# Low weight parts by accumulating GpSimd DMAs, and all row one-hots on VectorE, in one stage of a two-layer trunk

### Which function is being tuned?

```python
def peer_ffn(h, w_query, q_norm_peer, sub_keys_1, sub_keys_2, expert_u, expert_v):
    ...
    idx = jnp.take_along_axis(cand_i, top_pos, axis=-1)      # i1 * 128 + i2
    g = jax.nn.softmax(top_s, axis=-1)
    ...
    def block(args):
        hx, ix, gx = args
        u = jnp.take(expert_u, ix, axis=0)
        act = jax.nn.gelu(jnp.einsum('td,ted->te', hx, u))
        vv = jnp.take(expert_v, ix, axis=0)
        return jnp.einsum('te,ted->td', (gx * act).astype(vv.dtype), vv)
```

### What does the change do?

In the mix stage, the low parts are no longer made by VectorE. ScalarE writes the negated rounded tile (-hi) into the `lo` buffer, in a second pass over the raw tile; GpSimd then issues a DMA that adds the raw tile onto that buffer, 512 KB from on-chip memory to on-chip memory. Two such DMAs may be under way. A tile's low part counts as done when GpSimd has seen its DMA land, which it looks at after it has issued the next one. All row one-hots are made by VectorE in one operation for the 8 tokens of a step, beside the column one-hots; GpSimd and ScalarE make none. The row one-hots now hold 1 in place of 1/2^14, and the factor is applied where the outputs are copied at the end of the layer. VectorE waits for all low parts of the stage before it makes the first one of the next stage.

```diff
@@ gpsimd
-                wait_alone(pool, route_in, 8 * l + 2)
-                for quad in range(0, QUADS, 2):
-                    if quad >= 4:
-                        wait_alone(pool, hot_used, l * QUADS + (quad - 3))
-                    for r in range(4):
-                        t = quad * 4 + r
-                        e = nc.gpsimd.tensor_scalar(hot_slots[:, quad % 4 * 4 + r, :], iota, idx1T[:, t:t + 1],
-                                                    1.0 / GATE_UNIT, ALU.is_equal, ALU.mult)
-                    e.then_inc(hot_row[0], 1)
+                def added(n):
+
+                    wait_alone(pool, lo_added[n % 2], 16 * (l * (STEPS // 2) + n // 2 + 1))
+                    pool.sem_inc(lo_done, 1)
+
+                T0 = l * TILES + T_MIX + AHEAD
+                wait_alone(pool, lo_done, T0)
+                for n in range(STEPS):
+                    j = n + AHEAD
+                    pool.wait_ge(lo_base, l * STEPS + n + 1)
+                    pool.dma_start(lo[j % SPLIT][:, :], raw[j % RAW][:, :], accum_op=ALU.add).then_inc(lo_added[n % 2], 16)
+                    if n:
+                        added(n - 1)
+                added(STEPS - 1)
@@ scalar
-                act.wait_ge(route_in, 8 * l + 2)
-
-                def one_hot(quad):
-
-                    hots = hot_slots[:, quad % 4 * 4:quad % 4 * 4 + 4, :]
-                    if quad >= 4:
-                        act.wait_ge(hot_used, l * QUADS + (quad - 3))
-                    for r in range(4):
-                        e = nc.scalar.activation(hots[:, r, :], iota, ACT.Abs,
-                                                 bias=idx1T[:, quad * 4 + r:quad * 4 + r + 1], scale=-1.0)
-                    e.then_inc(hot_dist, 1)
-                    act.wait_ge(hot_dist, l * (QUADS // 2) + (quad // 2 + 1))
-                    nc.scalar.activation(hots, hots, ACT.Relu, bias=const[:, C_UNIT:C_UNIT + 1],
-                                         scale=-1.0 / GATE_UNIT).then_inc(hot_row[1], 1)
-
                 for j in range(4):
-                    if j == 2:
-                        one_hot(1)
                     early_group(EARLY // 4 - 1, j)
...
                 for n in range(STEPS):
                     head(L0 + (T_MIX + n + AHEAD), n + AHEAD)
+                    nc.scalar.activation(lo[(n + AHEAD) % SPLIT][:, :], raw[(n + AHEAD) % RAW][:, :], ACT.Copy, scale=-1.0)\
+                        .then_inc(lo_base, 1)
                     if n:
                         copy_g(n - 1)
                         activate(n - 1)
-                    if 2 * n + 3 < QUADS:
-                        one_hot(2 * n + 3)
@@ vector
-                def column_hots(n):
+                def one_hots(n):
 
                     if n >= 2:
                         dve.wait_ge(hot_used, l * QUADS + 2 * n - 2)
-                    return step(nc.vector.tensor_tensor(
-                        in_twos(hot_lo[:, n % 2, :, :]),
-                        iota.rearrange("p (i o) -> p i o", o=2).unsqueeze(1).to_broadcast([P, STEP_TOK, NKEYS // 2, 2]),
-                        tokens_of(idx2T, n), ALU.is_equal))
+                    numbers = iota.rearrange("p (i o) -> p i o", o=2).unsqueeze(1).to_broadcast([P, STEP_TOK, NKEYS // 2, 2])
+                    columns = step(nc.vector.tensor_tensor(in_twos(hot_lo[:, n % 2, :, :]), numbers, tokens_of(idx2T, n),
+                                                           ALU.is_equal))
+                    nc.vector.tensor_tensor(in_twos(hot_rows[:, n % 2, :, :]), numbers, tokens_of(idx1T, n), ALU.is_equal)
+                    return columns
...
                 for n in range(STEPS):
                     if 1 < n + 1 < STEPS:
-                        columns = column_hots(n + 1)
+                        columns = one_hots(n + 1)
                     if n:
                         times_g(n - 1)
                     if 1 < n + 1 < STEPS:
                         gated_hots(n + 1, columns)
-                    rest_of(L0 + (T_MIX + n + AHEAD), n + AHEAD)
                     if n:
                         times_act(n - 1)
...
+                dve.wait_ge(lo_done, L0 + T_DOWN + AHEAD)
                 with dve.Fori(0, LATE_AT // 4) as i:
                     for j in range(4):
                         down_group(i, j)
@@ tensor
-                    pe.wait_ge(hot_row[half], l * (QUADS // 2) + i * 4 + (j + 1))
                     for r in range(4):
                         out = wk[:, 2 + quad % 4, r * NKEYS:(r + 1) * NKEYS]
-                        rows = hot_slots[:, quad % 4 * 4 + r, :]
+                        rows = hot_rows[:, j % 2, half * 4 + r, :]
```

More of the change, by code:

```diff
@@ L106 @@
 C_ID, C_ONE, C_EPS, C_C, C_PICK = 0, 128, 256, 257, 257 + KC
-C_UNIT = 257 + KC + HEADS
-NCONST = C_UNIT + 1
+NCONST = 257 + KC + HEADS
 X_BLK, X_TRI, X_CM, X_BT = 0, 128, 256, 640
@@ L146, in trunk @@
         small = sb("small", [P, 96])
[L147 to L150, removed]
+        with nc.sbuf_tensor("routes", [P, SEQ], f32r) as routes:
+            pass
+        pairs = sb("pairs", [P, 4, SEQ, 2], f16)
+        idx1T, idx2T, gate_hi, gate_lo = (pairs[:, n, :, :] for n in range(4))
         iota = sb("iota", [P, NKEYS], f16)[:, :]
-        hot_slots = sb("hot_slots", [P, 16, NKEYS], f16)
+        hot_rows = sb("hot_rows", [P, 2, STEP_TOK, NKEYS], f16)
         ident = const[:, C_ID:C_ID + P]
@@ L191, in trunk @@
         ada_front = flat[:, 0:ADA_FIRST * 1024].rearrange("p (t c) -> p t c", t=ADA_FIRST)
-        ada_slot = [hot_slots[:, :, :].rearrange("p t i -> p (t i)").bitcast(f32),
+        ada_slot = [hot_rows[:, :, :, :].rearrange("p n t i -> p (n t i)").bitcast(f32),
                     projT[:, QA:QA + 4, :].rearrange("p k s -> p (k s)")]
@@ L338, in trunk @@
         hot_a = sem("hot_a")
-        hot_row = [sem("hot_row_even"), sem("hot_row_odd")]
         hot_used = sem("hot_used")
-        hot_dist = sem("hot_dist")
+        lo_base = sem("lo_base")
+        lo_added = [sem("lo_added_even"), sem("lo_added_odd")]
         g_times = sem("g_times")
@@ L856, in _ @@
                 act.wait_ge(f_half, l + 1)
-                nc.scalar.activation(ftok[:, 1, 0:512], wk[:, 4, :], ACT.Copy).then_inc(f_tok2, 1)
+                nc.scalar.activation(ftok[:, 1, 0:512], wk[:, 4, :], ACT.Copy, scale=1.0 / GATE_UNIT).then_inc(f_tok2, 1)
                 act.wait_ge(tile_done, L0 + TILES + SPLIT)
                 for b in range(2):
-                    nc.scalar.activation(ftok[:, b, 512:1024], wk[:, 3 + 2 * b, :], ACT.Copy).then_inc(f_tok2, 1)
+                    nc.scalar.activation(ftok[:, b, 512:1024], wk[:, 3 + 2 * b, :], ACT.Copy, scale=1.0 / GATE_UNIT)\
+                        .then_inc(f_tok2, 1)
                 if l + 1 < DEPTH:
@@ L1351, in _ @@
                     dve.wait_ge(route_tr, 6 * l + b + 1)
-                    nc.vector.tensor_copy(routes[:, b * P:(b + 1) * P], wk[:, b, 0:P]).then_inc(route_in, 1)
+                    nc.vector.tensor_copy(idx1T[:, b * P:(b + 1) * P, :], turned(0, b)).then_inc(route_in, 1)
                 for b in range(2):
@@ L1405, in _ @@
                 for n in range(2):
-                    columns = column_hots(n)
+                    columns = one_hots(n)
                     split_early(2)
@@ L1467, in _ @@
                 dve.wait_ge(f_half, l + 1)
-                nc.vector.tensor_copy(ftok[:, 0, 0:512], wk[:, 2, :]).then_inc(f_tok, 1)
+                nc.vector.tensor_scalar(ftok[:, 0, 0:512], wk[:, 2, :], 1.0 / GATE_UNIT, None, ALU.mult).then_inc(f_tok, 1)
                 for k in range(KC):
@@ L1977, in _lay_out @@
     const[:, C_EPS] = EPS
-    const[:, C_UNIT] = 1.0 / GATE_UNIT
     chunk = r // 64
```

### What does the profiler show before the change?

One profiled execution on the slowest core, in us unless ns is written; L12 is line 12 of the kernel. 1 busy time (PEld: TensorE's weight loads), 2 busy tenths in 40 slices (PEclk: granted clock), 3 DMA queues, 4 the chain that ended last, 5 costly groups with the idle time before them and its releaser, 6 DMA issues.

```text
span 2153.5 us, 42519 instructions
## 1 busy us (share of the span) xinstructions
PE 2114.2 (98%) x15008; PEld 1937.8 (90%) x15008; DVE 1659.5 (77%) x2943; ACT 1234.0 (57%) x2168; POOL 299.5 (14%) x298
## 2 busy tenths in 40 slices
PE   6999999999999999999999999999999999999999
PEld 5889999999999888888888899999999988888887
DVE  8787777889599856777577868788895997577765
ACT  4656575444588755445566565744445886544554
POOL 0210000000179500000002100000002992000000
PEclk8999999999999999999999999999999999999999
DMA  8466655555543457786554666455555334587764
GB/s 353 153 218 232 209 192 174 179 184 175 186 147 121 142 192 264 257 257 230 192 199 176 217 233 204 165 180 185 182 179 179 127 124 163 204 268 260 254 211 170
DMA packets 115438, 427.21 MB, mean 198 GB/s; under 512 B 12816, under 2 KB 13072, under 8 KB 113680
## 3 DMA queue, kind: packets, MB, share of 16 engines
q1 hardware_dynamic: 115344, 426.02, 57.9%
HBM read 424.92 MB, written 1.05 MB: 198 GB/s over the span
## 4 chain that ended last, share of the span: by engine, by line
PE 83%; DVE 14%; ACT 1%; DMA 1%; issue 0%; SPq 0%; ACTq 0%; DVEq 0%
PE pj L1486 16%; PE pj L1487 15%; PE pj L1488 15%; PE wk L1488 11%; PE wk L1486 11%; PE wk L1487 11%; DVE lo L878 4%; DVE arena L1394 3%; DVE hot_hi L1386 2%; DVE hot_lo L1377 2%; DVE hot_lo L1387 2%; PE wk L1616 1%; PE wk L1593 1%; DMA arena<-in_front 1%; PE wk L1609 1%; DVE arena L1401 1%
## 5 line engine op out<-in xcount | busy, mean ns | idle before, releaser
L878 DVE TENSOR_TENSOR lo<-raw,hi 128x1024 fp32r<-128x1024 f32 x683 | 842.9, 1236 | 413.7 <-ACT hi L501 409.7
L501 ACT ACTIVATE hi<-raw 128x1024 fp32r<-128x1024 f32 x683 | 720.6, 1056 | 409.5 <-PE wk L1488 341.4
L1486 PE MATMUL pj<-mov_hi,hi 128*128 128x256 f32 x3008 | 868.7, 289 | 11.6 <-DVE arena L1401 7.7
L1487 PE MATMUL pj<-mov_lo,hi 128*128 128x256 f32 x3008 | 850.5, 283 | 0.0
L1488 PE MATMUL pj<-mov_hi,lo 128*128 128x256 f32 x3008 | 850.1, 283 | 0.0
L1486 PEld LDWEIGHTS pj<-mov_hi,hi 128*128 128x128 f32 x3008 | 575.6, 191 | 28.8 <-DVE arena L1401 10.6
L1487 PEld LDWEIGHTS pj<-mov_lo,hi 128*128 128x128 f32 x3008 | 576.2, 192 | 0.1
L1488 PEld LDWEIGHTS pj<-mov_hi,lo 128*128 128x128 f32 x3008 | 575.8, 191 | 0.0
L1486 PE MATMUL wk<-hi,mov_hi 128*128 128x512 f32 x1024 | 398.6, 389 | 0.0
L1487 PE MATMUL wk<-lo,mov_hi 128*128 128x512 f32 x1024 | 398.5, 389 | 0.0
L1488 PE MATMUL wk<-hi,mov_lo 128*128 128x512 f32 x1024 | 398.4, 389 | 0.0
(11 more groups left out here) (212 smaller groups left out, 1946.6 us busy)
## 6 DMA issues: line engine op xcount, KB each, us to landing
raw<-in_stream SPq DMA_DIRECT2D x684, 512.0 KB, 3.3
arena<-in_ada SPq DMA_DIRECT2D x72, 512.0 KB, 4.7
hot_slots<-in_ada SPq DMA_DIRECT2D x24, 512.0 KB, 4.3
arena<-in_front SPq DMA_DIRECT2D x8, 1024.0 KB, 14.8
arena<-in_taba SPq DMA_DIRECT2D x2, 1536.0 KB, 7.7
arena<-in_keys SPq DMA_DIRECT2D x2, 1024.0 KB, 5.4
x<-in_xT SPq DMA_DIRECT2D x1, 1024.0 KB, 14.9
arena<-in_mix SPq DMA_DIRECT2D x2, 512.0 KB, 4.3
```

Of the source, the lines that this page charges most:

```text
L501: nc.scalar.activation(hi[j % SPLIT][:, :], raw[j % RAW][:, :], ACT.Copy).then_inc(hi_done, 1)
L878: nc.vector.tensor_tensor(lo[j % SPLIT][:, :], raw[j % RAW][:, :], hi[j % SPLIT][:, :].bitcast(f32), ALU.subtract).then_inc(lo_done, 1)
L1486: pe.matmul(out, w_h, m_h, start=first, stop=False)
L1487: pe.matmul(out, w_h, m_l, start=False, stop=False)
```

### How long did it take before?

| | |
|---|---|
| time, median of 3 runs | 2154.97 us (2154.63 to 2155.06) |
| time of the profiled execution | 2155.31 us |
| its span | 2153.5 us |
| PE / PEld busy | 98% / 90% |
| DVE / ACT / POOL busy | 77% / 57% / 14% |
| granted clock of TensorE, mean | 0.995 |
| DMA | 198 GB/s over the span |

### What was predicted before the run?

VectorE was taken to set the mix stages' pace, with TensorE next, capping the 40 us saving at some 23 us; 18 us was taken, as some waits stay: 2155 - 18 = 2137 us, range 2127 to 2185 us.

### Faster or slower?

New time over old: 0.9955, so close to no change.

| | before | after |
|---|---|---|
| time, median of 5 runs | 2155.06 us (2154.63 to 2155.46) | 2145.11 us (2144.39 to 2147.48) |
| ratio | | 0.9955, 95% interval 0.9944 to 0.9966 |
| first gate matmul of a mix stage to the first `v` matmul, layer 1 / 2 | 134.36 / 134.36 us | 129.29 / 128.05 us |

The change saves 9.9 us, where 18 were forecast. In the profiled executions, 2155.31 us before and 2147.48 us after (the longest of the five), the two mix stages got 5.1 + 6.3 = 11.4 us shorter, but the whole only 7.8 us. Just behind the stages TensorE waited 0.98 and 1.08 us for the last accumulates, which it didn't before; the other 1.5 us lie elsewhere outside the stages, and their cause is not shown.

The account below looks back on a forecast made before the run.

Parts of the forecast that it names:

- VectorE sets the pace, and TensorE comes next: In the two mix stages, 64 steps, VectorE alone is the chain of waits, 4.22 us a step; TensorE is close behind.
- The saving of 0.63 us a step can't be had in full, since TensorE allows some 23 us at most, 18 taken: VectorE's mix step falls to 3.59 us, 40 us in all; TensorE's idle weight loads cap it at 23, 18 taken.
- The accumulating DMA has two steps, about 7.7 us, to land, as only two may be under way: In the mix stages, each accumulating DMA may take about 7.7 us to land, with two under way; no row prices it.
- The engines' share would rise to 0.74 to 1.11: DMA engines, held 0.37 of the time by loads alone; each accumulate allowed one to two times a load's share.
- The way to a slower kernel, accumulates of 10 us: Accumulates land in 10 us, two at a time; mix steps take 5.0 us, adding 51 us: 2206 us; slower 0.32.
- The time as a whole: Whole kernel: 2137 us, range 2127 to 2185 us; faster by over 0.2% 0.58, within 0.2% 0.10, slower 0.32.

### Why the time fell, and why by half of what was forecast

The main cause of the gain: in the two mix stages VectorE set the step, at 4.22 us in mid-stage where TensorE needs 3.88, and the change takes the 1.23 us subtraction out of VectorE's chain and puts a 0.60 us one-hot in. With the one-hots moved but the subtraction left on VectorE the kernel took 2182.7 us, 27 us more than before; moving the subtraction to the accumulating DMAs brings that to 2145.1 us.

The main cause of what is missing: the load of a raw tile may start only when the low part of the tile in its buffer is done. That low part was a VectorE operation of 1.2 us; it is now a DMA of 7.2 us behind a second ScalarE pass of 1.0 us, and that DMA and the loads stretch each other. One turn of a raw buffer (load 7.54, ScalarE 0.95 + 1.05, accumulate 5.75, handing over 0.8) takes 16.10 us. That is one turn read in full; the median of 48 turns in the two stages is 16.4 us. Four buffers at TensorE's step of 3.88 us allow 15.5 us. The lead of three tiles hides this for 13 to 18 steps, then single steps of 4 to 5.6 us come. With the load waiting for ScalarE alone, and the same bytes moved (from a source tile that never changes), no step was late and the kernel took 2137.7 us.

Point by point:

- *VectorE sets the pace, and TensorE comes next*: right for most steps, but the loop of raw buffers, which binds late in the stage, is left out. TensorE's step of 3.88 us was reached in most steps, and with VectorE's row one-hots left out after the second step the time was 2146.6 us, no better.
- *The saving of 0.63 us a step can't be had in full, since TensorE allows some 23 us at most, 18 taken*: about right as a price of that part alone. With half of each load left out all steps ran at 3.88 us, each stage fell from 134.36 to 124.54 us, 19.6 us for both, and the kernel took 2135.6 us. The bound of 23 counted idle time of TensorE's weight loads, 7.9 + 2.5 us; the second part, before the gates' weight loads, doesn't go away. With half of each load left out it is still 2.7 us in 120 us.
- *The accumulating DMA has two steps, about 7.7 us, to land, as only two may be under way*: this step failed. It took the wrong limit. The accumulate landed in 7.2 us at the median, inside that bound, and with three under way the time was the same, 2145.9 us, where the load waited for the landing itself. The limit was the turn of the raw buffer, of which the landing is one link and the load, itself stretched by the accumulates (from 3.2 to 5.5 us at the median, 1680 to 1770 us), another. The sum had no term for it: 19.6 us were there, 9.9 came, and about 9.7 were lost. In the profiled execution, which was 2.4 us longer than the median, the stages hold (129.29 - 124.54) + (128.05 - 124.54) = 8.3 us of the loss, and just behind the stages TensorE waited 0.98 and 1.08 us for the last accumulates to be reported.
- *The engines' share would rise to 0.74 to 1.11*: it rose to 1.03. But that number decided nothing: with half of each load left out it was 0.98, with the load waiting for ScalarE alone 1.05, and neither run had a late step.
- *The way to a slower kernel, accumulates of 10 us*: it did not occur; the longest took 8.8 us. A slower kernel was near all the same, by the turn of the raw buffer: with three accumulates under way and each landing reported one issue later, it took 2175.4 us, though no accumulate took over 9.0 us.
- *The time as a whole*: 2145.1 us lies within the stated 2127 to 2185 us because that range reached far to the slow side, for accumulates that land late. That it covered the loss to the buffer loop, which the sum didn't have, is luck.

The Trainium skill (DMA: Bandwidth & Descriptors, Anatomy of one DMA) has about 2.0 us plus bytes over 436 GB/s for a GpSimd DMA, an estimated 3.2 us for 512 KB. This one, which accumulates and runs beside loads, took 4.6 us at least and 7.2 at the median, so the trace doesn't agree, and the measurement decides.

The same page of the Trainium skill (Queues, rings and completion order) says that each of a core's queues has its rings on the same 16 engines, and that an engine takes packets from its rings in turn. The trace agrees that loads and accumulates share something: with loads of half the size, the unchanged accumulates landed in 5.5 us in place of 7.1. The turn-taking itself no run here shows.

### What carries over to other kernels?

When an operation moves from an engine to a DMA, its buffers are held for the landing time and not for the operation's: add up one whole turn of each buffer (load, every reader, the landing, the report) with durations under load, and compare it with buffers times step. A lead of a few tiles hides a loop that is too slow until late in the stage, so read the last steps and not the mean. Where the report of a landing is handed on by an engine that also issues, look at what it waits for before it reports: one issue later cost 29.5 us here, with three accumulates under way.

### What did the runs show of the hardware?

An accumulating DMA of 512 KB from on-chip memory to on-chip memory landed in 4.6 to 8.8 us beside loads of the same size; its packets took 65.0% of 16 engines' time over 80 us for 10.18 MB, against 38.3% for 10.48 MB of loads, so about 1.75 times as much a byte. GpSimd was busy 0.87 us for each. A DMA busy share of 1.05 at 269 GB/s left every step on time, and 1.03 at 260 GB/s did not: the share sums the time of packets, and here it didn't tell how much room was left. VectorE's float32 subtraction took 1.13 us in the chain without GpSimd's and ScalarE's one-hots beside it and 1.23 us with them; whether that was GpSimd's doing was not tried apart.
